# Attention value products one query tile at a time

### Which function is being tuned?

```python
def attend(q, k, v):
    s = jnp.einsum('bqhd,bkhd->bhqk', q, k).astype(jnp.float32) * (1.0 / math.sqrt(q.shape[-1]))
    p = jax.nn.softmax(s, axis=-1)
    return jnp.einsum('bhqk,bkhe->bqhe', p.astype(v.dtype), v)
...
def diff_attention(q, k, v, lam):
    ...
    def attend(qb):
        s = jnp.einsum('bqhcd,bkhcd->bhcqk', qb, k).astype(jnp.float32) * scale
        p = jax.nn.softmax(s, axis=-1)
        a = p[:, :, 0] - lam_f * p[:, :, 1]
        o = jnp.einsum('bhqk,bkhd->bqhd', a, vf)
        return o.astype(v.dtype)
```

### What was edited?

Each query tile has its own value product, 128 columns wide (16 in the last tile of a head of layer 0), and its own copy into the output. The transposed weights have two buffers of 128 columns instead of one of 256. Every tile goes through the same order of work, one tile later than before. The batches of transposes have fixed banks (6, 6, 7), and the value products wait for the low parts of their own batches. Every operation on a last tile of 16 rows works on 16 rows instead of 128, so the queries are no longer padded. Cut to its core:

```diff
-    NB = -(-NT // 4)
+    NB = 3
...
-    LAG = 2
...
-    groups = [(h * NQ + i, min(2, NQ - i)) for h in range(heads) for i in range(0, NQ, 2)]
...
+    turns = (0, 1, 2) if NC == 2 else (0, 2, 1)
+    bank = (6, 6, 7)
+    count = lambda g, b: g * NB + turns.index(b) + 1
+    batch = lambda b: range(4 * b, min(4 * b + 4, NT))
+    live = lambda g: 0 <= g < NG
...
-        ah = k.sb(f"{name}_aT_hi", [P, NT, 2 * P], at0, F32R)
-        al = k.sb(f"{name}_aT_lo", [P, NT, 2 * P], at0 + NT * 1024, F32R)
+        ah = [k.sb(f"{name}_aT_hi{i}", [P, NT, P], at0 + i * NT * 1024, F32R) for i in range(2)]
+        al = [k.sb(f"{name}_aT_lo{i}", [P, NT, P], at0 + i * NT * 1024 + NT * 512, F32R) for i in range(2)]
...
-                            mm = pe.matmul(k.ps[:, 3 * (n % 2) + b, a:a + w], q[:, qa:qa + P], kk[:, key:key + w],
+                            mm = pe.matmul(k.ps[0:r, 3 * (n % 2) + b, a:a + w], q[:, qa:qa + r], kk[:, key:key + w],
...
                 def turn(g, b):
-                    t = g * NB + b
+                    r = rows(g)
                     if b == 0:
 
                         pe.wait_ge(s_A, g + 1)
-                    if before[t] and before[t][0] == "turn":
-
-                        pe.wait_ge(s_lo, before[t][1] + 1)
-                    elif before[t]:
-
-                        pe.wait_ge(s_o, before[t][1] + 1)
+                        if g:
+                            pe.wait_ge(s_lo, count(g - 1, 1))
+                    elif b == 1:
+                        pe.wait_ge(s_lo, count(g, 0))
+                    elif g:
+
+                        pe.wait_ge(s_o, g)
                     for j, kt in enumerate(batch(b)):
-                        tr = pe.transpose(k.ps[:, bank[t], j * P:(j + 1) * P], E[g % 3][:, kt * P:(kt + 1) * P], k.ident[:])
+                        tr = pe.transpose(k.ps[:, bank[b], j * P:j * P + r], E[g % 3][0:r, kt * P:(kt + 1) * P], k.ident[0:r, 0:r])
                     tr.then_inc(s_T, 1)
 
-                def pv(j, key_tiles):
-                    g, n = groups[j]
-
-
-                    w = sum(rows(g + x) for x in range(n))
-
-                    pe.wait_ge(s_lo, (g + n) * NB)
-                    if n * NB == 1 and j:
-                        pe.wait_ge(s_o, j)
-                    for t in key_tiles:
+                def pv(g, batches, first, last):
+
+                    pe.wait_ge(s_lo, max(count(g, b) for b in (*batches, 2)))
+                    r, x = rows(g), g % 2
+                    tiles_ = [t for b in batches for t in batch(b)]
+                    for t in tiles_:
                         vh, vl = v(g // NQ, t)
                         for i, (a, b) in enumerate(((vh, ah), (vl, ah), (vh, al))):
-                            mm = pe.matmul(k.ps[:, 7, 0:w], a, b[:, t, 0:w], start=(t == 0 and i == 0), stop=(t == NT - 1 and i == 2))
-                    if t == NT - 1:
+                            mm = pe.matmul(k.ps[:, 7, 0:r], a, b[x][:, t, 0:r], start=(first and t == tiles_[0] and i == 0),
+                                           stop=(last and t == tiles_[-1] and i == 2))
+                    if last:
                         mm.then_inc(s_pv, 1)
 
-                for g in range(NG + LAG + 1):
-                    i = g - LAG
-                    if g < NG:
-                        scores(g, 0)
...
+                for g in range(NG + 4):
+                    if NC == 2:
+                        if g < NG:
+                            scores(g, 0)
+                        if live(g - 3):
+                            turn(g - 3, 1)
+                            turn(g - 3, 2)
+                        if g < NG:
                             scores(g, 1)
-                        pv(group_of[i - 1], range(NT // 2, NT))
-                        if i < NG:
-                            turn(i, 0)
-                            turn(i, 1)
+                        if live(g - 2):
+                            turn(g - 2, 0)
+                        if live(g - 3):
+                            pv(g - 3, (0, 1, 2), True, True)
                     else:
...
+                        if g < NG:
+                            scores(g, 0, 0)
+                        if live(g - 3):
+                            turn(g - 3, 2)
+                        if g < NG:
+                            scores(g, 0, 1)
+                        if live(g - 3):
+                            turn(g - 3, 1)
+                            pv(g - 3, (0, 2), True, False)
+                        if g < NG:
+                            scores(g, 0, 2)
+                        if live(g - 3):
+                            pv(g - 3, (1,), False, True)
+                        if live(g - 2):
+                            turn(g - 2, 0)
```

More of the change, by code:

```diff
@@ L1047, in attention @@
     flat = k.ps[:].rearrange("p b w -> p (b w)")
-    window = lambda n: flat[:, 3 * (n % 2) * BANK + off:3 * (n % 2) * BANK + off + n_keys]
+    window = lambda n, r: flat[0:r, 3 * (n % 2) * BANK + off:3 * (n % 2) * BANK + off + n_keys]
     NG = heads * NQ
-    LAG = 2
     rows = lambda g: min(P, n_q - (g % NQ) * P)
-    groups = [(h * NQ + i, min(2, NQ - i)) for h in range(heads) for i in range(0, NQ, 2)]
[L1054 to L1065, removed]
+    turns = (0, 1, 2) if NC == 2 else (0, 2, 1)
[3 more added lines that the diff above has]
+    live = lambda g: 0 <= g < NG
     with phase(nc):
@@ L1080, in attention @@
             stacks.open(s_S, NQ * NC, stacks.built)
-        batch = lambda b: range(4 * b, min(4 * b + 4, NT))
         with nc.Block() as block:
@@ L1084, in _, with scores @@
             def _(pe):
[L1085 to L1091, removed]
+                def scores(g, c, part=None):
+                    n, r = g * NC + c, rows(g)
+                    passes = comps(g // NQ)[c]
+                    if part in (None, 0):
+                        if stacks and g % NQ == 0 and c == 0:
+                            stacks.wait_built(pe, g // NQ)
+                        if n >= 2:
+                            pe.wait_ge(s_exp, n - 1)
@@ L1092, in scores @@
                     qa = q0 + (g % NQ) * P
-                    passes = comps(g // NQ)[c]
-                    for j, (q, kk) in enumerate(passes):
+                    for j in range(len(passes)) if part is None else range(2 * part, min(2 * part + 2, len(passes))):
+                        q, kk = passes[j]
                         key = 0
                         for b, a, w in pieces:
-                            mm = pe.matmul(k.ps[:, 3 * (n % 2) + b, a:a + w], q[:, qa:qa + P], kk[:, key:key + w],
+                            mm = pe.matmul(k.ps[0:r, 3 * (n % 2) + b, a:a + w], q[:, qa:qa + r], kk[:, key:key + w],
@@ L1098, in scores @@
                                            start=(j == 0), stop=(j == len(passes) - 1))
                             key += w
-                    mm.then_inc(s_S, 1)
+                    if j == len(passes) - 1:
+                        mm.then_inc(s_S, 1)
                 def turn(g, b):
-                    t = g * NB + b
+                    r = rows(g)
                     if b == 0:
                         pe.wait_ge(s_A, g + 1)
-                    if before[t] and before[t][0] == "turn":
-                        pe.wait_ge(s_lo, before[t][1] + 1)
-                    elif before[t]:
-                        pe.wait_ge(s_o, before[t][1] + 1)
+                        if g:
[4 more added lines that the diff above has]
+                        pe.wait_ge(s_o, g)
@@ L1143, in _ @@
                             scores(g, 1)
-                        pv(group_of[i - 1], range(NT // 2, NT))
-                        if i < NG:
-                            turn(i, 0)
-                            turn(i, 1)
-                    else:
[L1149 to L1155, removed]
+                        if live(g - 2):
+                            turn(g - 2, 0)
@@ L1159, in exps @@
                 def exps(g, c):
-                    n = g * NC + c
+                    n, r = g * NC + c, rows(g)
                     act.wait_ge(s_nm, n + 1)
@@ L1164, in exps @@
                         act.wait_ge(s_T, (g - 2) * NB)
-                    if c == 0 and g >= 2:
+                    if c == NC - 1 and g >= 2:
                         act.wait_ge(s_rec, g - 1)
@@ L1171, in exps, with out @@
                     e = E[g % 3] if c == 0 else E1[g % 2]
-                    total = first_sums[:, g:g + 1] if NC == 2 and c == 0 else sums[:, g % 2:g % 2 + 1]
-                    act.activation(e[:, 0:n_keys], window(n), ACT.Exp, bias=nm[:, n % 4:n % 4 + 1], scale=scale,
+                    total = first_sums[0:r, g:g + 1] if NC == 2 and c == 0 else sums[0:r, g % 2:g % 2 + 1]
+                    act.activation(e[0:r, 0:n_keys], window(n, r), ACT.Exp, bias=nm[0:r, n % 4:n % 4 + 1], scale=scale,
                                    accum_out=total).then_inc(s_exp, 1)
                 def hi(g, b):
[L1177 to L1191, removed]
```

(120 more changed lines are left out.)

### What did one profiled run look like?

The page is one execution under the profiler, slowest core; times in us unless marked ns, Lnnn a source line. Parts: engine busy times, 40 slices in busy tenths (PEclk is TensorE's granted clock), DMA queues, the critical chain, the costliest instruction groups (busy, mean ns, idle before and its releaser), DMA issues. The chain is left out here.

```text
span 3399.6 us, 35599 instructions
## 1 busy us (share of the span) xinstructions
PE 2842.0 (84%) x14278; PEld 2360.0 (69%) x14278; DVE 1368.4 (40%) x1716; ACT 1044.5 (31%) x1576; POOL 583.1 (17%) x342
## 2 busy tenths in 40 slices
PE   7799565788779999999938999678877899968869
PEld 1477353587667888888828998467767898746647
DVE  2501455344343333333364101666644310167752
ACT  1411223354323111111132112266522211227740
POOL 0100210232100000000000000367520000038740
PEclk9899787899889999999969999889888899989989
DMA  8111100000211111111111111000022111100012
GB/s 365 38 44 42 32 0 28 22 1 1 87 37 44 50 44 49 49 49 45 42 76 49 38 44 55 14 1 1 1 90 85 49 38 50 50 13 1 1 50 99
DMA packets 41449, 159.29 MB, mean 47 GB/s; under 512 B 5856, under 2 KB 8288, under 8 KB 38752
## 3 DMA queue, kind: packets, MB, share of 16 engines
q1 hardware_dynamic: 41312, 157.40, 12.9%
HBM read 144.67 MB, written 12.71 MB: 46 GB/s over the span
## 5 line engine op out<-in xcount | busy, mean ns | idle before, releaser
L1097 PE MATMUL ps<-st_k,st_q 128*128 128x264 f32 (+1 forms) x816 | 177.9, 359 | 33.1 <-PEq L67 21.8
L1268 DVE TENSOR_REDUCE da_negmax<-ps 128x1 f32<-128x1040 f32 x136 | 167.1, 1233 | 34.3 <-PE ps L1097 33.0
L1655 DVE SCALAR_TENSOR_TENSOR res<-ps,gates,res 128x1024 f32<-128x1024 f32 x64 | 79.2, 1279 | 226.1 <-PE ps L1704 226.1
L1097 PEld LDWEIGHTS ps<-st_k,st_q 128*128 128x128 f32 x816 | 130.5, 211 | 50.5 <-issue 24.9
L1242 POOL TENSOR_TENSOR da_E<-da_E,da_F 128x1040 f32<-128x1040 f32 x68 | 164.1, 2413 | 5.7
L1704 PE MATMUL ps<-ff_h_lo,ff_wh 128*128 128x512 f32 x512 | 157.7, 389 | 0.0
L1704 PE MATMUL ps<-ff_h_hi,ff_wh 128*128 128x512 f32 x512 | 157.7, 389 | 0.0
L1704 PE MATMUL ps<-ff_h_hi,ff_wl 128*128 128x512 f32 x512 | 157.7, 389 | 0.0
L1618 ACT ACTIVATE ff_wh<-ff_raw 128x1024 fp32r<-128x1024 f32 x64 | 67.6, 1057 | 284.1 <-PE ps L1704 278.4
L1692 PE MATMUL ps<-ffn_in_hi,ff_wh 128*128 128x512 f32 x480 | 149.1, 392 | 2.2 <-DVE ff_wl L1641 2.2
L1114 PE MATMUL ps<-ident,da_E 128*128 128x128 f32 x612 | 109.6, 295 | 48.4 <-DVE da_aT_lo L1278 45.0
(11 more groups left out here) (422 smaller groups left out, 6860.5 us busy)
## 6 DMA issues: line engine op xcount, KB each, us to landing
ff_raw<-w_ff SPq DMA_DIRECT2D x64, 512.0 KB, 3.6
ada_w<-w_ada SPq DMA_DIRECT2D x12, 2048.0 KB, 14.9
wo_raw<-w_out SPq DMA_DIRECT2D x24, 512.0 KB, 4.4
residual_spill<-res SPq DMA_DIRECT2D x2, 4160.0 KB, 11.2
res<-xT SPq DMA_DIRECT2D x2, 4096.0 KB, 21.7
pqk_raw<-w_in SPq DMA_DIRECT2D x16, 512.0 KB, 3.8
pg_raw<-w_in SPq DMA_DIRECT2D x16, 512.0 KB, 3.6
pv_raw<-w_v SPq DMA_DIRECT2D x32, 256.0 KB, 2.6
```

What stands on the lines that cost most here:

```text
L1097: mm = pe.matmul(k.ps[:, 3 * (n % 2) + b, a:a + w], q[:, qa:qa + P], kk[:, key:key + w], start=(j == 0), stop=(j == len(passes) - 1))
L1268: dve.tensor_reduce(nm[:, n % 4:n % 4 + 1], window(n), AX.X, ALU.max, negate=True).then_inc(s_nm, 1)
L1655: last = dve.scalar_tensor_tensor(out=res[:, m, :], in0=k.ps[:, 4 * s + 2 * t:4 * s + 2 * t + 2, :].rearrange("p c w -> p (c w)"), scalar= ...
```

### How fast was the old version?

| what | value |
|---|---|
| median of 3 runs | 3402.04 us (3401.44 to 3403.51) |
| profiled execution | 3401.42 us, span 3399.6 us |
| mean granted TensorE clock | 0.92 of full |
| TensorE busy (matmul) | 2842.0 us, 84% |
| VectorE, ScalarE, GpSimd busy | 1368.4, 1044.5, 583.1 us |
| latent stage, 655 to 890 us | TensorE busy 199.72 us, clock 0.97 |
| differential layer 0, 2211 to 2470 us | TensorE busy 214.61 us, clock 0.88 |
| differential layer 1, 3054 to 3272 us | TensorE busy 177.74 us, clock 0.94 |

### Faster or slower?

Slower: a run takes 1.2% more time than it did.

The changed kernel took 3445.43 us (median of 4, 3440.57 to 3446.55) against 3402.78 us before (median of 4): 43 us or 1.23% slower, ratio 1.0123 with a 95% interval of 1.0105 to 1.0140. The profiled execution took 3440.57 us with a span of 3438.8 us, 39.2 us longer than the span before.

A forecast was written before the change was run, and what follows sets the result against it. TensorE was taken to set the pace in the three attention stages. The terms +28 us latent, +21 us differential, +15 us bank 6 waits and -14 us for 16-row tiles made about +50 us: 3450 us predicted, range 3418 to 3490 us.

The forecast's parts named there:

- A product of 128 columns costs about 0.11 us, as much as a wide one: Value products in the attention stages: weight load, not width, sets the pace, so 30 or 27 more matmuls of 0.11 us per pair.
- The latent stage grows by 28 us: Latent attention stage: 3.3 us of added matmuls less 1.55 us idle, +1.75 us per pair over 16 pairs.
- The idle time that the new order could return: TensorE's short waits for transposes: 1.55 us per latent pair and 2.35 us per differential pair, all given back.
- The differential stages grow by 21 us: Both differential attention stages: 3.0 us of added matmuls less 2.35 us idle, +0.65 us per pair over 32 pairs.
- 15 us for waits in bank 6 of PSUM: Turnaround of bank 6 between query tiles: some waits left, perhaps 0.2 us a tile, +15 us.
- The tiles of 16 rows give 14 us back: Four 16-row tiles of the first differential stage get cheaper and half-clock stretches beside them may shorten, -14 us.
- The strongest way to the other side: Value products: 128 columns cost half of 256, about 0.06 us, all idle goes, time near 3310 us; faster given 0.07.

### Why was the prediction right, and where its terms were off?

The main cause of the 43 us is that the change doubles the number of value products, and each costs the load of its stationary values whatever its width. Products of 16, 128 and 256 columns start 0.112, 0.112 and 0.118 us apart at full clock; with 64 stationary columns for 128 the distance fell to 0.060 us and the kernel to 3327.11 us; with every product streamed at twice the width the time stayed at 3448.48 us. With the narrow products put into the old order alone the kernel took 3569.16 us, 167 us above before. With half of the products left out of the changed kernel, so that its matmuls number 14258 for 14278 before, it took 3329.41 us. So the doubling costs about 116 us in the new order, and the new order with the cheaper last tiles gives 73 us back.

The Trainium skill gives the price of such a load on its page "TensorE: Matmul & The Clock Gate", section "LDWEIGHTS (loading the stationary operand)": it goes by columns, at P/1.2 ns, and not by rows. By that an estimate is 107 ns for 128 columns and 53 ns for 64. The traces agree at full clock: 0.112 and 0.060 us between starts. At half clock 128 stationary columns took 0.213 us, which that rule does not give, and no run here varies the rows.

The prediction, 3450 us for 3445.43, was right in direction, mechanism and size. By its parts:

- *A product of 128 columns costs about 0.11 us, as much as a wide one.* Right, 0.112 us. The evidence was in the trace before: the products of 16 columns at half clock, scaled to full, and 128 x 128 products of another stage.
- *The latent stage grows by 28 us (1.75 us a pair of query tiles).* Too much: with what stands before it, it grew by 9.7 us, and a steady pair by 0.91 us. The idle time that the new order could return was mis-sized. It was read as 1.55 us a pair, length less the busy time of TensorE's matmuls. But that busy time is a union of records that overlap in the pipeline: a start-to-start distance is 0.112 us and one record 0.28 us, so at each wait the last matmul's tail counts as work. The weight-load queue showed 39.8 us of waits in that stage before, 2.5 us a pair, and 6.0 us after. Also the granted clock rose from 0.97 to 0.99 there. The sum nearly closes: +50 us of products, -33.8 us of waits, and some -4 us of clock (an estimate: half of the 14 and 5 us that 0.97 of 232 us and 0.99 of 244 us leave at half clock) make 12 us; from its first exponential to its last copy-out the stage grew from 224.6 to 236.3 us. The Trainium skill, on its page "Trainium Kernel Development and Optimization", section "Best Practices", judges how far a kernel is from the roofline by MFU (the share of the peak rate that is used) and by the busy share of LDWEIGHTS, not by that of the matmuls. The trace bears that out for the idle time: in the steady latent pair before, the weight loads were busy 11.05 of 13.75 us, which leaves 2.70 us, the matmuls 12.20, which leaves 1.55; products worth 3.2 us more made the pair 0.91 us longer, so 2.3 us came back.
- *The differential stages grow by 21 us, and by 15 us for waits in bank 6 of PSUM.* A steady pair of layer 1 went from 12.69 to 13.40 us, +0.71 us, where 0.65 us and two waits of 0.2 us had been forecast (over 68 tiles such waits are 14 us, not 15). The wait ahead of the first batch of transposes, for the low part that still reads bank 6, was under-sized: 0.60 us in each tile, not 0.2; the old waits that vanished were again larger than the busy time told. Such pairs make 11.4 us of the 19.1 us by which layer 1, with what follows it, grew. The prediction had no term for the rest; the traces show where most of it lies. Each tile now comes one tile later in the order, and the first pair's last product 3.9 us later after the memset that opens the stage (31.9 us for 28.0). The last five pairs grew by 8.2 us together, not 3.6, because the old ones took some 11.6 us there and less at the very end. The starts of the products of two of them in the trace before stand 11.67 us apart:

```profile
3240.97 0.39 PE L1129 MATMUL ps<-da_aT_hi,v_hi 128*128 128x256 f32 x1 [0.27 <-DVE da_aT_lo L1278]
...
3252.64 0.38 PE L1129 MATMUL ps<-da_aT_hi,v_hi 128*128 128x256 f32 x1 [1.61 <-DVE da_aT_lo L1278]
```

- *The tiles of 16 rows give 14 us back.* From the first products of the first head to those of the fourth, layer 0, with a last tile of 16 rows in each head, shrank by 4.0 us (186.2 to 182.2), and layer 1, which has none, grew by 9.1 (151.4 to 160.5). That is 4.4 us for each of three last tiles, if the layers are otherwise alike, where 3.5 had been forecast. At the end of layer 0 the changed kernel ran at half clock from 2466 us on; over whole layers, each with what follows it, the difference is only some 9 us (+10.4 and +19.1). The last tiles were not tested alone.

By stages, each with what stands around it, the prediction had 28 us in the latent one and 22 us in the other two; measured were 9.7 and 29.5 us. The two errors have opposite signs, so that the total came within 5 us is in part luck.

The strongest way to the other side, 128 columns at half the price of 256, is ruled out by the 0.112 us. With 64 stationary columns, where a product does cost 0.060 us, the kernel took 3327.11 us, so the forecast of 3310 us for that case was fair; only its condition does not hold.

### What carries over to other kernels?

Before a matmul is cut or batched along its moving side, read the distance between starts at two widths: where it is the same, as 0.112 and 0.118 us were here, the number of matmuls is what is paid and not their columns. That it is the stationary load, and not a fixed cost, takes a run with fewer stationary columns (0.060 us with 64). Read the idle time that a reordering could return from the waits of the weight-load queue, not from the matmuls' busy share. Take the steady pace from more than one place of a stage: the old pairs took 12.69 us in one head of layer 1 and 11.67 us in its last. A better order of work and a dearer instruction can come in one change; each was worth tens of microseconds here, and running one part alone is what separates them.

### What did the runs show of the hardware that was not expected?

The granted clock differed with what stood beside the narrow products. With products of 128 columns in the old order, where waits part the bursts, the clock fell to 1.2 GHz within layer 1 (mean 0.87); with the same products in the new order it stayed at 2.4 GHz in every stretch from 3098 to 3298 us (mean of the stage 0.97). Under the 16-column products it fell while TensorE was issuing them 0.11 us apart without a wait; with those products streamed twice, 32 columns, and all others at 256, it stayed at full there. What of the two widths did that was not separated, and width alone does not settle it: in the changed kernel the clock did not fall beside the second head's 16-column products, and with 64 stationary columns, where such products started 0.058 us apart, it fell beside none of the first three heads'. The cause stays open.
